# Two RMS norms and an mlp opening rebuilt from column factors, two-tile openings, and an output in quarters

## The edit

- `mix_out` opens with two tiles at once: both do their blocks 0 to 11 before either needs blocks 12 to 15.
- After a mix_out tile ScalarE squares it and keeps `mg = mix * post gain * mlp gain`; VectorE sums the squares and keeps `og = mix * post gain`. ScalarE also makes `xg = x * mlp gain`. The factor of norm_post is computed as a column (one token per partition, 2 columns), and spread to all partitions by a product with the identity, into PSUM.
- The mlp's input is `mg * factor + xg`, in five pieces; the factor of the mlp's own norm is left out of it. ReLU squared lets a positive factor per token pass through the mlp, and the output norm divides it out: its epsilon is multiplied by `(mean of x*x + eps)` and `1e-6`, the "square".
- `mlp` opens with two tiles that take these pieces in turn. The residual x and the sum of its squares are computed during the up tiles of the mlp's first round ("hidden").
- At the end, squares and the gain are made after each down tile of the last round, the factor again in columns; the residual and the output transfer go by quarters.
- One root is taken ahead in `bc_act`.

```diff
+        def opening_two(pe, phase_name, accs, rh, rl, n, split):
+
+            for kts in (range(12), range(12, KT)):
+                for t, acc in enumerate(accs):
+                    q = FIRST[phase_name] + t
+                    pe.wait_ge(hi_done, q + 1)
+                    for kt in kts:
+                        if t == 0 and kt % split.size == 0:
+                            pe.wait_ge(split.V.sem, split.V.at(f"l{kt // split.size}"))
+                        nc.tensor.matmul(acc[:, 0:n], wh[:, q % 2, kt, :], rh[:, kt, 0:n], start=(kt == 0), stop=False)
+                        nc.tensor.matmul(acc[:, 0:n], wh[:, q % 2, kt, :], rl[:, kt, 0:n], start=False, stop=False)
+                    for kt in kts:
+                        if kt % 8 == 0:
+                            pe.wait_ge(lo_done, 2 * q + kt // 8 + 1)
+                        ins = nc.tensor.matmul(acc[:, 0:n], wl[:, q % 2, kt, :], rh[:, kt, 0:n], start=False,
+                                               stop=(kt == 15))
+                    if kts[-1] == KT - 1:
+                        ins.then_inc(tile_done, 1)
...
+            nc.scalar.activation(st[:, ROOT:ROOT + 1], eps[:, 3:4], ACT.Sqrt)
...
-        mix_out = Product("mix_out", "mix_out", (hh, hl), SEQ, og, add=False, split=split_m)
-        norm_post = Norm("norm_post", og, SEQ, 1, [("mix_post", og, None)], residual=xT,
-                         written=mix_out.written(), after="mlp")
-        split_mlp = Split("split_mlp", og, (hh, hl), SEQ)
-        norm_mlp = Norm("norm_mlp", xT, SEQ, 1, [("mlp_pre", og, split_mlp)],
-                        written=(norm_post.V, [norm_post.V.at(f"r{4 * k + 3}") for k in range(4)]))
-
-
+        PIECES = ((range(0, 2), 2), (range(2, 4), 3), (range(4, 8), 4), (range(8, 12), 2), (range(12, 16), 4))
...
+        fx = carve([("pair", PAIR), ("r", 4, 256), ("sq", 4, 256), ("mg", KT, 256), ("xg", KT, 256), ("sum", 256),
+                    ("both", KT), ("col", 2), ("mean", 2), ("square", 2)])
+        run, squares = fx["mg"][:, 0:4, :], (fx["mg"][:, 4:8, :], fx["mg"][:, 8:12, :])
+        sums = ps[:, 6, 0:4].rearrange("p (a b) -> p a b", b=2)[:, :, 0]
+        factor = ps[:, 7, 0:SEQ]
...
+        def column_sums(pe, src, steps):
+            for b in range(2):
+                ins = mm(ps[:, 6, 2 * b:2 * b + 2], src[:, 128 * b:128 * b + 128], c("ones")[:, 0:2])
+            ins.then_inc(steps.sem, steps.step("sum"))
+
+        def spread_column(pe, col, steps):
+            for b in range(2):
+                ins = mm(factor[:, 128 * b:128 * b + 128], col[:, b:b + 1].to_broadcast([128, 128]), c("ident"))
+            ins.then_inc(steps.sem, steps.step("all"))
+
+        def mix_pe(pe):
+            A, T, V = SX["a"], SX["t"], SX["v"]
+            opening_two(pe, "mix_out", (ps[:, 0, :], ps[:, 1, :]), hh, hl, SEQ, split_m)
+            for t in range(2, KT):
+                if t >= 4:
+                    pe.wait_ge(V.sem, V.at(f"g{t - 4}"))
+                tile(pe, "mix_out", t, 0, 0, [(ps[:, t % 4, :], hh, hl, ALL)], SEQ).then_inc(tile_done, 1)
+            pe.wait_ge(V.sem, V.at(f"s{KT - 1}"))
+            column_sums(pe, fx["sum"], T)
+            pe.wait_ge(V.sem, V.at("col"))
+            spread_column(pe, fx["col"], T)
...
+        def mlp_opening(pe):
+            A, V = SX["a"], SX["v"]
+            first_ = FIRST["mlp"]
+
+            def high(k):
+                pe.wait_ge(A.sem, A.at(f"n{k}"))
+                for t in range(2):
+                    q = first_ + t
+                    pe.wait_ge(hi_done, q + 1)
+                    for kt in PIECES[k][0]:
+                        nc.tensor.matmul(ps[:, t, 0:SEQ], wh[:, q % 2, kt, :], hh[:, kt, 0:SEQ], start=(kt == 0),
+                                         stop=False)
+                    pe.wait_ge(lo_done, 2 * q + PIECES[k][0][0] // 8 + 1)
+                    for kt in PIECES[k][0]:
+                        nc.tensor.matmul(ps[:, t, 0:SEQ], wl[:, q % 2, kt, :], hh[:, kt, 0:SEQ], start=False,
+                                         stop=False)
+
+            def low(k):
+                pe.wait_ge(V.sem, V.at(f"l{k}"))
+                for t in range(2):
+                    q = first_ + t
+                    for kt in PIECES[k][0]:
+                        ins = nc.tensor.matmul(ps[:, t, 0:SEQ], wh[:, q % 2, kt, :], hl[:, kt, 0:SEQ], start=False,
+                                               stop=(kt == KT - 1))
+                    if k == len(PIECES) - 1:
+                        ins.then_inc(tile_done, 1)
+            pe.wait_ge(V.sem, V.at("g13"))
+            high(0)
+            for k in range(1, len(PIECES)):
+                high(k)
+                low(k - 1)
+            low(len(PIECES) - 1)
...
+        def mix_act(act):
+            A, T, V = SX["a"], SX["t"], SX["v"]
+            for t in range(KT):
+                acc = ps[:, t % 4, 0:SEQ]
+                act.wait_ge(tile_done, done("mix_out", t))
+                if t < KT - 1:
+                    round_weights(act, "mix_out", t + 2)
+                if t >= 3:
+                    act.wait_ge(V.sem, V.at(f"s{t - 2}"))
+                nc.scalar.activation(ps[:, 5 + t % 2, 0:SEQ] if t else fx["sum"], acc, ACT.Square)\
+                    .then_inc(A.sem, A.step(f"q{t}"))
+                if t == 0:
+                    act.wait_ge(V.sem, V.at("both"))
+                nc.scalar.activation(fx["mg"][:, t, :], acc, ACT.Copy, scale=fx["both"][:, t:t + 1])\
+                    .then_inc(A.sem, A.step(f"m{t}"))
+                for j in XG_AT.get(t, ()):
+                    if j == 0:
+                        act.wait_ge(x_back, 16)
+                    nc.scalar.activation(fx["xg"][:, j, :], xT[:, j, 0:SEQ], ACT.Copy, scale=p("mlp_pre", j))\
+                        .then_inc(A.sem, A.step(f"x{j}"))
+            act.wait_ge(V.sem, V.at("var"))
+            nc.scalar.activation(fx["col"], fx["col"], ACT.Sqrt)\
+                .then_inc(A.sem, A.step("root"))
+            round_weights(act, "mlp", 1)
+            for k in range(len(PIECES)):
+                f, n, u_ = piece(k)
+                act.wait_ge(V.sem, V.at(f"u{k}"))
+                nc.scalar.activation(hh[:, f, 0:SEQ], u_, ACT.Copy)\
+                    .then_inc(A.sem, A.step(f"n{k}"))
...
+            for t in range(KT):
+                if t:
+                    dve.wait_ge(A.sem, A.at(f"q{t}"))
+                    if t > 1:
+                        dve.wait_ge(V.sem, V.at(f"s{t - 1}"))
+                    nc.vector.tensor_tensor(fx["sum"], fx["sum"], ps[:, 5 + t % 2, 0:SEQ], ALU.add)\
+                        .then_inc(V.sem, V.step(f"s{t}"))
+                dve.wait_ge(A.sem, A.at(f"m{t}"))
+                nc.vector.tensor_scalar(og[:, t, 0:SEQ], ps[:, t % 4, 0:SEQ], p("mix_post", t), None, ALU.mult)\
+                    .then_inc(V.sem, V.step(f"g{t}"))
+            dve.wait_ge(T.sem, T.at("sum"))
+            nc.vector.tensor_scalar(fx["col"], sums, 1.0 / D, eps[:, 1:2], ALU.mult, ALU.add)\
+                .then_inc(V.sem, V.step("var"))
+            dve.wait_ge(A.sem, A.at("root"))
+            nc.vector.reciprocal(fx["col"], fx["col"])\
+                .then_inc(V.sem, V.step("col"))
+
+            def both(k):
+                f, n, u_ = piece(k)
+                if k >= 2:
+                    dve.wait_ge(V.sem, V.at(f"l{k - 2}"))
+                if k == 3:
+                    dve.wait_ge(V.sem, V.at("l1"))
+                nc.vector.tensor_tensor(u_, fx["mg"][:, f, :], over_tokens(n), ALU.mult)\
+                    .then_inc(V.sem, V.step(f"t{k}"))
+                dve.wait_ge(V.sem, V.at(f"t{k}"))
+                nc.vector.tensor_tensor(u_, u_, fx["xg"][:, f, :], ALU.add)\
+                    .then_inc(V.sem, V.step(f"u{k}"))
+
+            def rest(k):
+                f, n, u_ = piece(k)
+                dve.wait_ge(A.sem, A.at(f"n{k}"))
+                nc.vector.tensor_tensor(hl[:, f, 0:SEQ], u_, hh[:, f, 0:SEQ].bitcast(F32), ALU.subtract)\
+                    .then_inc(V.sem, V.step(f"l{k}"))
+            dve.wait_ge(T.sem, T.at("all"))
+            both(0)
+            for k in range(1, len(PIECES)):
+                both(k)
+                rest(k - 1)
+            rest(len(PIECES) - 1)
...
+                        pe.wait_ge(SN2["v"].sem, SN2["v"].at("f2"))
+                        column_sums(pe, fx["mg"][:, 12, :], SN2["t"])
...
+            mlp_opening(pe)
...
+            pe.wait_ge(SO["v"].sem, SO["v"].at(f"s{KT - 1}"))
+            column_sums(pe, fx["sum"], SO["t"])
+            pe.wait_ge(SO["v"].sem, SO["v"].at("col"))
+            spread_column(pe, fx["col"], SO["t"])
...
+            def output(t):
+                Q, W = SO["a"], SO["v"]
+                act.wait_ge(V.sem, V.at(f"d{t}", 3))
+                if t >= 3:
+                    act.wait_ge(W.sem, W.at(f"s{t - 2}"))
+                nc.scalar.activation(ps[:, 5 + t % 2, 0:SEQ] if t else fx["sum"], og[:, t, 0:SEQ], ACT.Square)\
```

(167 more changed lines are left out.)

## The program it belongs to

```python
def _rms_norm(x, gain):
    y = x * lax.rsqrt(jnp.mean(x * x, axis=-1, keepdims=True) + 1e-6)
    return y * gain

...
    mix = m @ w_out                                   # "mix_out"
    x = x + _rms_norm(mix, norm_mix_post)             # "norm_post"
    hdn = jnp.square(jax.nn.relu(_rms_norm(x, norm_mlp_pre) @ w_mlp_up))
    x = x + _rms_norm(hdn @ w_mlp_down, norm_mlp_post)  # "norm_out"
```

## Where the time went without the edit

| | |
|---|---|
| time, median of 3 | 2703.34 us (2701.4 to 2703.43) |
| profiled execution | 2707.28 us, span 2705.2 us |
| TensorE (PE) busy | 2604.6 us, 96% of the span |
| GpSimd (POOL) busy | 1889.8 us, 70% |
| ScalarE (ACT) busy | 1205.1 us, 45% |
| VectorE (DVE) busy | 997.0 us, 37% |
| granted TensorE clock, mean | 0.979 |

### Its profile

One profiled execution on the slowest core, in us unless ns is written; L12 is line 12 of the kernel. 1 busy time (PEld: TensorE's weight loads), 2 busy tenths in 40 slices (PEclk: granted clock), 3 DMA queues, 4 the chain that ended last, 5 costly groups with the idle time before them and its releaser, 6 DMA issues.

```text
span 2705.2 us, 57178 instructions
## 1 busy us (share of the span) xinstructions
PE 2604.6 (96%) x23930; PEld 2519.5 (93%) x23930; DVE 997.0 (37%) x1394; ACT 1205.1 (45%) x1435; POOL 1889.8 (70%) x786
## 2 busy tenths in 40 slices
PE   6999999998999999999999999999799999999996
PEld 5999999898998999999898999999699999999996
DVE  3444444326666341124434443250431130220412
ACT  3444444454666655444434352433343343443432
POOL 3766677676665787556566665888388888888884
PEclk8999999999999999899999999999899999999998
DMA  4555455454444566444444444566266666666663
GB/s 166 155 150 149 148 155 154 130 171 132 135 148 133 165 186 204 138 131 142 131 143 144 130 146 120 171 202 185 74 186 185 182 187 187 186 184 184 182 188 105
DMA packets 120024, 425.62 MB, mean 157 GB/s; under 512 B 12672, under 2 KB 18944, under 8 KB 119552
## 3 DMA queue, kind: packets, MB, share of 16 engines
q1 hardware_dynamic: 115104, 416.54, 51.9%
q10 hardware_dynamic: 4704, 5.77, 0.7%
HBM read 418.07 MB, written 4.19 MB: 156 GB/s over the span
## 4 chain that ended last, share of the span: by engine, by line
PE 92%; DVE 4%; ACT 2%; issue 1%; DMA 0%; SPq 0%; ACTq 0%; DVEq 0%
PE ps L218 20%; PE ps L220 20%; PE ps L227 20%; PE ps L272 16%; PE ps L1814 3%; PE ps L263 3%; PE ps L259 2%; PE ps L258 2%; PE ps L1107 2%; ACT wh L199 1%; DVE og L376 1%; DVE hl L304 1%; PE ps L790 1%; PE ps L1706 1%; PE ps L1708 1%
## 5 line engine op out<-in xcount | busy, mean ns | idle before, releaser
L2529 POOL TENSOR_TENSOR wl<-raw,wh 128x1024 fp32r<-128x1024 f32 x782 | 1889.6, 2438 | 781.3 <-ACT wh L199 780.7
L199 ACT ACTIVATE wh<-raw 128x2048 fp32r<-128x2048 f32 x391 | 748.0, 1913 | 667.9 <-PE ps L227 430.6
L218 PE MATMUL ps<-hh,wh 128*128 128x256 f32 (+1 forms) x3184 | 793.1, 287 | 30.8 <-DVE hl L304 26.6
L220 PE MATMUL ps<-hl,wh 128*128 128x256 f32 (+1 forms) x3184 | 789.2, 286 | 0.0
L218 PEld LDWEIGHTS ps<-hh,wh 128*128 128x128 f32 x3184 | 607.0, 191 | 37.8 <-issue 20.0
L220 PEld LDWEIGHTS ps<-hl,wh 128*128 128x128 f32 x3184 | 608.8, 191 | 0.0
L227 PE MATMUL ps<-hh,wl 128*128 128x256 f32 (+1 forms) x3184 | 418.1, 284 | 0.0
L227 PEld LDWEIGHTS ps<-hh,wl 128*128 128x128 f32 x3184 | 399.5, 189 | 0.0
L218 PE MATMUL ps<-gh,wh 128*128 128x256 f32 x1264 | 303.2, 281 | 0.0
L220 PE MATMUL ps<-gl,wh 128*128 128x256 f32 x1264 | 302.9, 281 | 0.0
L218 PEld LDWEIGHTS ps<-gh,wh 128*128 128x128 f32 x1264 | 239.1, 189 | 0.6 <-issue 0.6
(11 more groups left out here) (374 smaller groups left out, 2949.4 us busy)
## 6 DMA issues: line engine op xcount, KB each, us to landing
raw<-weights SPq DMA_DIRECT2D x782, 512.0 KB, 3.6
xT<-tokens SPq DMA_DIRECT2D x1, 2176.0 KB, 8.7
spill<-xT ACTq DMA_DIRECT2D x1, 2048.0 KB, 14.3
xT<-spill ACTq DMA_DIRECT2D x1, 2048.0 KB, 8.9
out<-xT SPq DMA_DIRECT2D x1, 2048.0 KB, 7.5
C<-consts SPq DMA_DIRECT2D x1, 2000.0 KB, 11.9
arena<-lora ACTq DMA_DIRECT2D x4, 384.0 KB, 3.2
P<-params SPq DMA_DIRECT2D x1, 125.0 KB, 12.8
```

The lines of the kernel that those rows point to most:

```text
L199: nc.scalar.activation(wh[:, m % 2, :, :].rearrange("p a b -> p (a b)"), raw[:, 2 * (m % 2):2 * (m % 2) + 2, :, :].rearrange("p a b c -> p ...
L218: nc.tensor.matmul(acc[0:m, 0:n], wh[:, slot, kt, 0:m], rh[:, kt, 0:n], start=(kt == kts[0]), stop=False)
L220: nc.tensor.matmul(acc[0:m, 0:n], wh[:, slot, kt, 0:m], rl[:, kt, 0:n], start=False, stop=False)
L2529: nc.gpsimd.tensor_tensor(wl[:, s // 2, h, :], raw[:, s, :, :], wh[:, s // 2, h, :].bitcast(F32), ALU.subtract)\
```

## On the chip

Faster: a run takes 1.6% less time than it did.

The changed kernel takes 2662.24 us (median of 4 runs, 2650.03 to 2664.04) against 2703.39 us before (2701.4 to 2706.19): a ratio of 0.9836, 95% interval 0.9821 to 0.9852, a gain of 40.0 to 48.4 us by the interval. The two medians lie 41.2 us apart (0.985). The profiled execution has a span of 2660.4 us, 44.8 less than before.

The account below looks back on a forecast made before the run. TensorE was taken to bound the kernel almost everywhere, with the change acting where it starves. Minus 5.5, minus 23.5, minus 11.8 and perhaps 0.3 of cost sum to about minus 40: 2663 us, range 2656 to 2675.

Parts of the forecast that it names:

- Opening of mix_out: From the last bc matmul to the first mix_out tile's end: two tiles' matmuls cover the waits for splits, minus 5.5 us.
- The give-back for the third tile's later weights: In mix_out's opening, the third tile's weights are rounded only after both tiles are nearly done, giving back about 1.3 us.
- Between mix_out and mlp: From mix_out's end to the second mlp tile's end: 51.0 us before, 27.5 afterwards, minus 23.5 us.
- The factor: Between mix_out and mlp, the factor in columns (square, sum, two small products, root) costs about 4.5 us.
- VectorE's passes over the 16 blocks: Between mix_out and mlp: three passes, 1.22 us per four blocks, so 14.7 us, with waits 16.5.
- The last products: Between mix_out and mlp, the last products take 1.5 us.
- the lower clock: Between mix_out and mlp, a low clock of TensorE costs 2.5 us.
- wait for the third tile's weights: Between mix_out and mlp, the third tile's weights cost 2.5 us.
- The end: From 2675.74 us to the kernel's end: 29.5 us before, 17.7 afterwards, minus 11.8 us.
- eight passes: At the kernel's end, eight VectorE passes of 1.22 us each take 10.5 us with waits.
- the hidden norm: In the first mlp round its work, with the last round's squares, fits into idle engine time, costing TensorE perhaps 0.3 us.
- The other side: Between tiles, added ScalarE and VectorE work delays weight rounding in many tiles and eats the gains: 2712 us; slower 0.02.

## Looking back

### Why the prediction came out right, with one term missed

The prediction was 2663 us, measured were 2662.24. The main cause of the outcome is what it named: TensorE stands far less between mix_out and mlp and at the end. The profile shows 26.1 us gained between the end of mix_out and the fourth mlp tile (62.4 us before, 36.3 after) and 12.6 after the last tile (29.5 and 16.8). The terms in turn:

- Opening of mix_out, predicted minus 5.5: measured 5.7 (98.0 us from bc to the end of mix_out, then 92.3). With the one-tile opening alone put back, 98.0 us and a 4.3 us wait for the last splits returned. The give-back for the third tile's later weights was put at 1.3: TensorE waits 0.6 us, and the first three tiles take 18.0 us, 1.0 more than three of 5.68.
- Between mix_out and mlp, predicted minus 23.5: measured 26.1. The factor took 3.0 us from the last tile to VectorE's first pass, not 4.5; VectorE's passes over the 16 blocks then took 15.0 us (1898.8 to 1913.8), not 16.5. The last products took 2.4 and not 1.5, the lower clock cost the third tile 1.8 and not 2.5. The 2.25 us wait for the third tile's weights was as foreseen (2.5). The mechanism divides up: with the second norm alone left out of the kernel before, the stretch fell by 13.9 us. The other 12.2 of the change are those of factors as columns (a reciprocal of 0.18 us in place of 1.76), of the residual kept out of the path, of the finer pieces and of the second opening tile; these four were not separated, but for the last one: with only one mlp tile in the opening the stretch was 2.2 us longer. A second opening tile hides 5.7 us of matmuls in the wait, and gives most of that back, since both tiles end together, neither weight slot was free before, and the third tile's weights are rounded (1.9 us) while TensorE stands.
- The end, predicted minus 11.8: measured 12.6. Factor 3.9 us (predicted 4), eight passes 9.7 (10.5), last transfer 3.2 (3.2). With the output in one transfer the end was 4.7 us longer.
- The term that failed is the hidden norm (the residual and the sum of its squares, computed during the first mlp round). The prediction let this work, and the squares of the last round, fit into the engines' idle time at a cost of perhaps 0.3 us, without a working for the length of the instructions or for when TensorE's share of it could start. The mlp from its fourth tile on is 5.0 us longer (711.5 against 706.5). With both operands in SBUF and GpSimd busy with the weights, a 128x256 addition takes 2.4 to 2.6 us instead of 0.41, a 128x1024 one 3.4 instead of 1.2; the short lengths stand in the same trace, for those additions that began in one of GpSimd's gaps of 0.3 to 0.4 us. The last fold came late. TensorE, which takes its instructions in order, stood 2.8 us before up tile 13 for column sums that nobody needed then, spent 0.6 us on the sums themselves, and lost some 1.6 us at the lower clock (sixteen matmuls at 0.21 us in place of 0.12): 5.0 together. Two edits show it, each alone: with the column sums two tiles later the stretch was 706.7 us, and with the last additions in a form that has one operand in PSUM (five instructions instead of three, each 0.41 to 0.68 us) 707.0. The share of the clock shows in the run with one opening mix_out tile: it had the same 2.8 us wait, its clock stayed at 1.00, and the stretch was 710.1.

The page before had the warning: the group L2404, 128x256 with two operands in the arena, has a mean of 1637 ns, where the residual's additions of this size (L368), made while GpSimd is idle, take 420 ns. The Trainium skill's page "SBUF — State Buffer", section "SBUF: two separate sides", says that VectorE with two SBUF inputs and GpSimd take a shared pair of ports as an exclusive lock for the whole instruction. The traces agree on VectorE's side: 128x256 instructions of this kind are stretched to about one of GpSimd's 2.4 us, unless they begin while GpSimd is idle (0.41 us). Those that read one operand from PSUM are not stretched: in the mlp opening a 128x1024 one takes 1.23 us while GpSimd works (1902.16) and 1.23 while it is idle (1905.35).

The sum. The local terms give 5.7 + 26.1 - 5.0 + 12.6 = 39.4 us, where about 40 were predicted and 41.2 lie between the medians. So the mechanism of the three gains held, but that the total came out within 1 us is luck: gains under-estimated by 3.6 us together met a cost missed by 4.7, and single executions of the changed kernel lay between 2650.03 and 2664.04. The profiled pair differs by 5.3 us more, before the changed part begins. That is scatter: with the same instructions up to there, bc ended anywhere from 1803.4 to 1808.9 us in the profiled executions of the changed kernel and its five variants, and at 1805.8 and 1808.8 in the kernel before and its one variant. The time to the end of bc must be taken off before two profiles are compared. It also means that edits of 2 to 5 us, the later column sums and the PSUM form among them, are shown by their stretch, and not by the whole times, whose intervals overlap with that of the change. Stretches that an edit left alone agreed within 0.8 us over these executions (91.5 to 92.3, 35.5 to 36.3), but for the clock's 1.5 us above.

The other side, that added work delays the rounding of weights in many tiles, did not happen: behind the opening tiles and outside of tile 13 TensorE has no wait in the mlp.

### What to carry to other kernels

Where a norm stands between two products, look for what can pass through the second one (a positive factor per token passes through ReLU squared and is divided out by the next norm), and keep factors as columns until they are spread. Work "hidden" under a busy TensorE has two costs to look up: the length of its instructions beside GpSimd, not alone, and the place of TensorE's own part of it, which should be put well behind the latest time at which its input can come. Open with two tiles only when the weights for the third have somewhere to go; here the second tile was worth 2.2 us of its 5.7.

### What the runs showed of the hardware

- A VectorE addition of 128x256 with both operands in SBUF took 0.41 us if it began while GpSimd was idle, and 1.7 to 2.6 us if it began while GpSimd worked on SBUF tiles. With one operand in PSUM it took 0.42 us beside GpSimd too.
- A wait of 2.8 us before tile 13, and the 0.6 us of small products (2 columns each) that ended it, were followed, after six fast matmuls, by 3.4 us at the lower of the clock's two levels (matmuls at 0.21 us), and the clock granted over 1975 to 2005 was 0.94; without the wait it was 1.00. A short stall can cost more than its own length, here about 1.6 us more. It does not always: of the four profiled executions with a wait of 2.8 to 3.0 us there, three show the fall (711.5, 711.5 and 711.7 us from the fourth up tile to the last down tile), and the one with one opening mix_out tile does not (710.1). Why is open.
- In the opening of the mlp the low clock cost little until the pieces were done, since VectorE's pieces set the pace: the granted clock was 0.50 from 1900 to 1905 and VectorE was busy 4.9 of those 5 us. With one opening mlp tile the clock stayed at 0.50 from 1903 to 1919, and the tile still ended only 0.2 us later after mix_out.

```profile
1900.00:1905.00 5.00, 4.06 (x19) 4.09 (x20) 4.90 (x7) 1.50 (x3) 4.34 (x2) 0.50 0.35 105
```

- One output transfer of 2048 KB took 7.5 us, one of 512 KB 2.9 us, so that a quarter of the bytes takes 39% of the time; the quarters cost nothing here, as three of them run under VectorE's passes.
